# Expert up products of the second half: the high weights against high and low x in one product of 512 columns, the two halves of the bank summed on VectorE

### What does this kernel compute?

```python
def peer_ffn(x, wq, subkeys, u_tab, v_tab):
    ...
    q = (xf @ wq).astype(f32).reshape(n, PEER_HEADS, 2, PEER_HALF)
    s = jnp.einsum('nhpd,hpkd->nhpk', q, subkeys.astype(f32))
    top_s, top_i = lax.top_k(s, PEER_TOPK)
    ...
    best_s, best_j = lax.top_k(cand_s, PEER_TOPK)
    expert = jnp.take_along_axis(cand_i, best_j, axis=-1)
    gate = jax.nn.softmax(best_s, axis=-1)
    ...
    def one_block(args):
        xb, eb, gb = args
        h = jax.nn.gelu(jnp.einsum('nd,nhkd->nhk', xb, u_tab[eb], preferred_element_type=f32), approximate=False)
        return jnp.einsum('nhk,nhkd->nd', (gb * h).astype(xb.dtype), v_tab[eb])
    ...
def finish_layer(x, y_rwkv, y_attn, w_o, ln1_g, ln1_b, peer_wq, peer_subkeys, peer_u, peer_v, ln2_g, ln2_b):
    mix = jnp.concatenate([y_rwkv, y_attn], axis=-1) @ w_o
    x = layer_norm(DN_ALPHA * x + mix, ln1_g, ln1_b)
    return layer_norm(DN_ALPHA * x + peer_ffn(x, peer_wq, peer_subkeys, peer_u, peer_v), ln2_g, ln2_b)
```

### What does the change do?

In the up tiles of the second half the two pieces of x, high and low, lie in one tensor, so that one instruction can stream both: 256 columns of high and 256 of low against the high weights, into the two halves of a bank. The product of the low weights with high x is added into the first half. VectorE then adds the two halves of the bank (`join`) into a buffer `whole` in SBUF, behind its lowering of tile t+2, and ScalarE's Gelu reads this buffer and waits for it. All other tiles are as before.

```diff
--- before.py
+++ after.py
@@ -1828,16 +1828,16 @@
     x_rows = nc.dram_tensor("x_rows", [TS, D], F32, kind="Internal").ap()
     g_rest = nc.dram_tensor("g_rest", [STEPS, P, G8 * EH], F32, kind="Internal").ap()
     with ExitStack() as st:
-        y_sum, high = sbuf_both(nc, st, "pe_high", [P, KT, NY])
-        y_out, low = sbuf_both(nc, st, "pe_low", [P, KT, NY])
-        y_sum, y_out = (y[:].rearrange("p k t -> p (k t)")[:, 0:2 * D].rearrange("p (s d) -> p s d", s=2)
-                        for y in (y_sum, y_out))
-        cx.phase(peer_experts, a, o, xT, ident, x_rest, gb, ones, high, low, y_sum, y_out, g_rest, x_rows)
-
-
-def peer_experts(cx, a, o, xT, ident, x_rest, gb, ones, high, low, y_sum, y_out, g_rest, x_rows):
+        rows, pieces = sbuf_both(nc, st, "pe_pieces", [P, 2, KT, NY])
+        y_sum, y_out = (rows[:, n].rearrange("p k t -> p (k t)")[:, 0:2 * D].rearrange("p (s d) -> p s d", s=2)
+                        for n in range(2))
+        cx.phase(peer_experts, a, o, xT, ident, x_rest, gb, ones, pieces, y_sum, y_out, g_rest, x_rows)
+
+
+def peer_experts(cx, a, o, xT, ident, x_rest, gb, ones, pieces, y_sum, y_out, g_rest, x_rows):
 
     nc = cx.nc
+    high, low = pieces[:, 0], pieces[:, 1]
     SL = 4
     tiles = peer_tiles()
     NT = len(tiles)
@@ -1873,8 +1873,8 @@
         gain = [lay("gain0", [P, D])]
         rest = [sb(f"rest{s}", [P, EH, G8]) for s in range(3)]
         arena_at = -(-nc.sbuf_base // 32) * 32
-        sb("arena", [P, 4576])
-        arena = Arena(nc, "px_arena", arena_at, 4576 * 4)
+        sb("arena", [P, 4608])
+        arena = Arena(nc, "px_arena", arena_at, 4608 * 4)
 
         sk = [arena(f"sk{s}", [P, P]) for s in range(SL)]
         q = [arena(f"q{s}", [P, 3 * P]) for s in range(2)]
@@ -1904,6 +1904,7 @@
         u_x.append(arena("u_x1", [P, HALF]))
         arena.used = halves_at
         v_row.append(arena("v_row1", [P, D]))
+        whole = [arena(f"whole{s}", [P, ND]) for s in range(2)]
         arena.used = halves_at
         gain.append(arena("gain1", [P, D]))
         own_x, own_rows, own_mean = xT[:, :, ND:NY], rest[2][:].rearrange("p e t -> p (e t)"), h[0][:, 0:P]
@@ -1933,6 +1934,7 @@
         diffed, exped, chose, turned, picked = (cx.sem(f"px_{x}") for x in
                                                 ("diffed", "exped", "chose", "turned", "picked"))
         built, placed, timed, spread = (cx.sem(f"px_{x}") for x in ("built", "placed", "timed", "spread"))
+        halves_joined = cx.sem("px_halves_joined")
         rest_copied = cx.sem("px_rest_copied")
         rest_stored = [cx.sem(f"px_rest_stored{s}") for s in range(3)]
         rest_loaded = [cx.sem(f"px_rest_loaded{s}") for s in range(3)]
@@ -1959,6 +1961,7 @@
         v_tiles = [t for t, x in enumerate(tiles) if x[0] == "v"]
         nth_v = {t: n for n, t in enumerate(v_tiles)}
         nth_u = {t: n for n, t in enumerate(t for t, x in enumerate(tiles) if x[0] == "u")}
+        nth_joined = {t: n for n, t in enumerate(t for t, x in enumerate(tiles) if x[:2] == ("u", 1))}
         weighed_at, n = {}, 0
         for t in nth_u:
             if ahead[tiles[t][1]][tiles[t][2]]:
@@ -2144,15 +2147,20 @@
                     _, hf, i = tiles[t]
                     n = nth_u[t]
                     m = ahead[hf][i] * G8
-                    act.wait_ge(used, t + 1)
+                    if t in nth_joined:
+                        act.wait_ge(halves_joined, nth_joined[t] + 1)
+                        product = whole[nth_joined[t] % 2]
+                    else:
+                        act.wait_ge(used, t + 1)
+                        product = bank[t % SL]
                     if m:
                         if weighed_at[t] > 2:
                             act.wait_ge(weighed, weighed_at[t] - 2)
-                        ins = act.activation(h[weighed_at[t] % 2][:, 0:m], bank[t % SL][:, 0:m], ACT.Gelu)
+                        ins = act.activation(h[weighed_at[t] % 2][:, 0:m], product[:, 0:m], ACT.Gelu)
                     if m < ND:
                         if hf and i == 0:
                             act.wait_ge(g_lowered, 2 * G)
-                        ins = act.activation(gates[:, i, m:ND], bank[t % SL][:, m:ND], ACT.Gelu)
+                        ins = act.activation(gates[:, i, m:ND], product[:, m:ND], ACT.Gelu)
                     ins.then_inc(emptied, 1)
 
                 def spread_gates(hf, k):
@@ -2251,9 +2259,15 @@
                             pe.wait_ge(x_low, k // 4 + 1)
                         if t == KT and k % 4 == 0:
                             pe.wait_ge(x_low, 5 + k // 4)
-                        mm = split_product(pe, bank[t % SL][:, 0:n], w_high[t % 2][:, k * P:k * P + P],
-                                           w_low[t % SL][:, k * P:k * P + P], high[:, k, 0:n], low[:, k, 0:n],
-                                           k == 0, k == KT - 1)
+                        w_h, w_l = w_high[t % 2][:, k * P:k * P + P], w_low[t % SL][:, k * P:k * P + P]
+                        if t in nth_joined:
+                            pe.matmul(bank[t % SL][:, 0:2 * ND].rearrange("p (a c) -> p a c", a=2), w_h,
+                                      pieces[:, :, k, 0:ND], start=k == 0, stop=False, skip_group_check=True)
+                            mm = pe.matmul(bank[t % SL][:, 0:ND], w_l, high[:, k, 0:ND], start=False,
+                                           stop=k == KT - 1, skip_group_check=True)
+                        else:
+                            mm = split_product(pe, bank[t % SL][:, 0:n], w_h, w_l, high[:, k, 0:n], low[:, k, 0:n],
+                                               k == 0, k == KT - 1)
                     mm.then_inc(used, 1)
 
                 def down(t):
@@ -2709,6 +2723,14 @@
                         ins = v.tensor_scalar(first[k % 2][:, n, :], iota[:], picks[:, 0, tok + n:tok + n + 1],
                                               picks[:, 2, tok + n:tok + n + 1], ALU.is_equal, ALU.mult)
                     ins.then_inc(built, 1)
+
+                def join(t):
+                    n = nth_joined[t]
+                    v.wait_ge(used, t + 1)
+                    if n >= 2:
+                        v.wait_ge(emptied, freed[t - 2])
+                    v.tensor_reduce(whole[n % 2], bank[t % SL][:, 0:2 * ND].rearrange("p (a c) -> p c a", a=2), AX,
+                                    ALU.add).then_inc(halves_joined, 1)
 
                 def weigh(t):
                     _, hf, i = tiles[t]
@@ -2782,6 +2804,8 @@
                         scale_own()
                     if 0 <= t - KT < PER_HEAD * PH + 5:
                         select(t - KT)
+                    if t in nth_joined:
+                        join(t)
                     if x[0] == "u":
                         weigh(t)
                     for hf, k in after[t]:
```

### Where does the old version spend its time?

One profiled execution on the slowest core, in us unless ns is written; L12 is line 12 of the kernel. 1 busy time (PEld: TensorE's weight loads), 2 busy tenths in 40 slices (PEclk: granted clock), 3 DMA queues, 4 the chain that ended last, 5 costly groups with the idle time before them and its releaser, 6 DMA issues.

```text
span 3219.5 us, 46327 instructions
## 1 busy us (share of the span) xinstructions
PE 2889.5 (90%) x18470; PEld 2477.4 (77%) x18470; DVE 1932.8 (60%) x3369; ACT 1089.3 (34%) x1338; POOL 220.0 (7%) x296
## 2 busy tenths in 40 slices
PE   3999956999996578778999999999999999999997
PEld 2999925887873233468999999988889999977786
DVE  3344426666656565246699998866766554444555
ACT  2222211111112111123444443355555543333442
POOL 0000000000003200200000000111212110010000
PEclk7999957899897555889999999999999999999998
DMA  2444310000003601534344544589998877777553
GB/s 116 150 156 155 125 41 7 21 11 11 22 11 106 213 9 53 209 142 152 133 176 172 174 164 176 200 321 337 339 333 339 322 274 264 261 280 267 178 205 134
DMA packets 145044, 544.14 MB, mean 169 GB/s; under 512 B 25417, under 2 KB 43698, under 8 KB 113618
## 3 DMA queue, kind: packets, MB, share of 16 engines
q1 hardware_dynamic: 109394, 402.78, 35.3%
q0 software_dynamic: 26240, 105.14, 9.4%
q10 hardware_dynamic: 9216, 33.56, 2.6%
HBM read 524.53 MB, written 16.80 MB: 168 GB/s over the span
## 4 chain that ended last, share of the span: by engine, by line
PE 45%; DVE 10%; issue 1%; ACT 1%; DMA 0%; SPq 0%; ACTq 0%; DVEq 0%
PE px_bank L254 11%; PE px_bank L255 10%; PE px_bank L256 10%; PE px_pair L254 4%; PE px_pair L255 3%; PE px_pair L256 3%; DVE px_w_r L2465 3%; PE px_pair L2308 2%; PE px_pair L2345 1%; DVE px_arena_top L2514 1%; DMA px_w<-in_w_o 0%; DVE px_arena_bi L2519 0%; DVE px_arena_chosen L2577 0%; DVE px_arena_hit L2569 0%; DVE px_arena_hit L2560 0%
## 5 line engine op out<-in xcount | busy, mean ns | idle before, releaser
L2465 DVE TENSOR_TENSOR px_w_r<-px_w,px_wh 128x2048 fp32r<-128x2048 f32 x287 | 657.5, 2291 | 516.8 <-ACT px_wh L2089 513.7
L2089 ACT ACTIVATE px_wh<-px_w 128x2048 fp32r<-128x2048 f32 x287 | 549.7, 1915 | 937.7 <-PE px_bank L256 760.2
L254 PE MATMUL px_bank<-pe_high_r,px_wh 128*128 128x256 f32 (+1 forms) x2560 | 735.1, 287 | 26.5 <-DVE pe_low_r L2391 14.4
L255 PE MATMUL px_bank<-pe_low_r,px_wh 128*128 128x256 f32 (+1 forms) x2560 | 733.5, 287 | 0.0
L256 PE MATMUL px_bank<-pe_high_r,px_w_r 128*128 128x256 f32 (+1 forms) x2560 | 729.3, 285 | 0.0
L254 PEld LDWEIGHTS px_bank<-pe_high_r,px_wh 128*128 128x128 f32 x2560 | 487.5, 190 | 43.5 <-issue 25.9
L255 PEld LDWEIGHTS px_bank<-pe_low_r,px_wh 128*128 128x128 f32 x2560 | 486.3, 190 | 0.0
L256 PEld LDWEIGHTS px_bank<-pe_high_r,px_w_r 128*128 128x128 f32 x2560 | 483.8, 189 | 0.0
L254 PE MATMUL in_acc<-mixT_r,in_wh 128*128 128x304 f32 x784 | 239.2, 305 | 40.5 <-DVE in_w_r L314 40.5
L255 PE MATMUL in_acc<-x_inT_r,in_wh 128*128 128x304 f32 x784 | 238.2, 304 | 0.0
L256 PE MATMUL in_acc<-mixT_r,in_w_r 128*128 128x304 f32 x784 | 237.0, 302 | 0.0
(11 more groups left out here) (479 smaller groups left out, 4362.0 us busy)
## 6 DMA issues: line engine op xcount, KB each, us to landing
px_w<-in_peer_u SPq DMA_DIRECT2D x128, 1024.0 KB, 4.9
px_w<-in_peer_v SPq DMA_DIRECT2D x128, 1024.0 KB, 5.8
in_w<-in_w_in SPq DMA_DIRECT2D x49, 1024.0 KB, 4.8
px_w<-in_peer_wq SPq DMA_DIRECT2D x16, 1024.0 KB, 4.8
px_lay_u_x<-x_rows ACTq DMA_DIRECT2D x32, 512.0 KB, 7.0
px_arena_u_x<-x_rows ACTq DMA_DIRECT2D x32, 512.0 KB, 6.9
px_w<-in_w_o SPq DMA_DIRECT2D x15, 1024.0 KB, 4.9
pq_pages<-in_kv_pages SPq DMA_DIRECT2D x48, 256.0 KB, 6.6
```

Source lines behind the costliest of these rows:

```text
L254: pe.matmul(out, w_high, high, start=start, stop=False, skip_group_check=True)
L255: pe.matmul(out, w_high, low, start=False, stop=False, skip_group_check=True)
L2089: act.activation(w_high[t % 2][:], w[t % SL][:], ACT.Copy).then_inc(raised, 1)
L2465: v.tensor_tensor(w_low[t % SL][:], w[t % SL][:], w_high[t % 2][:], ALU.subtract) \
```

### How long did it take before?

| what | value |
| --- | --- |
| time, median of 3 runs | 3221.08 us (3220.04 to 3222.4) |
| times of the single runs | 3222.4, 3220.04, 3221.08 us |
| span of the profiled execution, first to last instruction | 3219.5 us |
| busy in the span: PE / PEld / DVE / ACT | 2889.5 / 2477.4 / 1932.8 / 1089.3 us |
| mean granted TensorE clock in the span | 0.908 of full speed |
| high, low and correction products of 256 columns into `px_bank` (L254, L255, L256) | 735.1, 733.5 and 729.3 us, 2560 each |
| VectorE lowering a tile (L2465) | 287 times, 2291 ns each |
| ScalarE raising a tile (L2089) | 287 times, 1915 ns each |
| second up pass in the trace | from about 2431 to about 2817 us |

### What was predicted before the run?

TensorE paces the second up pass, but the new order makes a loop that is longer in its first 32 tiles: +32 us, less 1 of slack and 5 gained in the other 32, +26 us. Forecast 3247 us, 8 times in 10 3231 to 3264.

### Did it help?

Change in run time: +1.0%.

The changed kernel takes 3254.72 us (median of 4 runs, 3250.92 to 3257.32); the kernel before took 3221.56 us beside it (median of 4). The ratio is 1.0101, with a 95% interval of 1.0087 to 1.0116: 33 us slower. The profiled execution took 3255.27 us, its span is 3253.1 us.

A forecast was written before the change was run, and what follows sets the result against it.

The forecast's parts named there:

- The pacing engine: Second up pass: TensorE sets the pace, 5.67 us for a tile of 48 products, and ScalarE's next raise waits for it.
- The loop in the first half: First 32 tiles of the second up pass: raise, lowering, sum and Gelu run in turn, about 6.7 us a tile, +32 us.
- 1 us of slack: First 32 tiles of the second up pass: about 1 us of slack is used up before the loop costs time.
- the hops: Loop of the second up pass, first 32 tiles: about 0.3 us a tile.
- The second half: Other 32 tiles: loop of 5.3 to 5.5 us, just under TensorE's new 5.5; gain of 0.17 us each, 5 us.
- The gain of the product: Second up pass: one product of 512 replaces two of 256, 0.344 us a block for 0.355, 11 us of TensorE time.
- The way in which the change could have been faster: Second up pass: ScalarE and VectorE find slack, the loop never ends last, all 11 us arrive, 3210 us; chance of faster 0.08.

### Why was the prediction right, and where its sum was off?

**What the outcome is due to.** The changed kernel is 33 us slower, and 28.8 us of that stand in the second up pass, because VectorE's new sum of tile t stands behind its lowering of tile t+2. The lowering waits for ScalarE's raise of t+2, Gelu of t waits for the sum, and ScalarE's raise of t+3 stands behind Gelu. Four steps that overlapped became a loop, with the spread and the sample tokens' row work inside, 6.77 us a tile in the first 32 tiles, where TensorE had needed 5.71. With the sum moved ahead of the lowering, and nothing else changed, the kernel took 3216.8 us instead of 3254.7. With the order alone put into the kernel before, through a copy of one column, it took 3237.2 us instead of 3221.9.

**The pacing engine.** The prediction said that TensorE sets the pace of the pass. Right: before, TensorE is busy 50 of 50 us there and the raise waits for it. In the changed kernel it is busy 43.25 of 50 us in the first half.

**The loop in the first half.** Forecast: 6.7 us a tile, +32 us over 32 tiles, less 1 us of slack. Measured: 6.77 us a tile, +34.1 us over the 32 intervals. The trace shows the loop in the very order that was forecast. From start to start its pieces are 1.94 us (raise), 2.21 (lowering), 0.71 (sum), 0.82 (Gelu and spread), and in turn 1.13 for the row product or 1.04 for the row sum. But the forecast's own terms do not add up to its 6.7: 1.9 (raise), 2.2 (lowering), 0.65 (sum), 0.3 (hops from engine to engine), 0.7 (Gelu and spread) and 1.15 or 1.2 for the row work make 6.9 us a tile, which would be +39 us over 32 tiles and +33 us in all. The trace has next to nothing for the hops: 0.04 us from raise to lowering, 0.03 us from sum to Gelu, and the sum starts 0.08 us before the lowering is recorded as ended. So the 6.7 came so near by luck, since the slip in adding took away about what the hops had too much; and that +33 us would have met the measured time is no merit of those terms either, as the pass itself took only 28.8 us more. The sum was priced by another VectorE addition with 512 columns of PSUM, 0.676 us, and the instruction took 0.683 us. The Trainium skill ("TensorE: Matmul & The Clock Gate", section "Architectural detail: the array is 16× 32×32, not 1× 128×128") says that ScalarE and VectorE run their queues strictly in order. The trace agrees: ScalarE sat idle 2.96 to 4.09 us ahead of Gelu with the raise of the next tile behind it.

**The second half.** Forecast: the loop falls just under TensorE's tile, and a small gain stays, 5 us. Measured: TensorE is busy all 50 of 50 us from 2700 us on, and the gain is 4.1 us. Right in kind, and 1 us too large. The raise waited for TensorE again there, in 10 of some 16 tiles and at most 1.5 us, so the loop did fall under TensorE's tile.

**The gain of the product was mis-sized.** Forecast: one block of 128 columns takes 0.344 us instead of 0.355, 11 us over 64 tiles, and a tile 5.50 us instead of 5.67. Measured, with Gelu reading the bank directly and no sum at all: 0.348 us a block, and in the first half of the pass 5.57 us a tile instead of 5.71, which would make 9.0 us over 64 tiles; by the pass as a whole it is 8.2 us. Two things were off. The long product was priced at the 0.226 us of a product of 512 columns in the down pass; in the up pass, with its columns in two pieces and the short product behind it, 0.231 us lie between the two starts, 5 us over 1024 blocks, of which the short products at 0.117 us give about 1 us back. Against that the old tile was priced too low, by about 2 us over the pass: 423 products in 50 us take in those that had begun before the stretch, and from start to start a product took 0.119 us, not 0.118 (0.357 us a block). Whether the two-part operand or the change between lengths makes the long product longer was not separated. The Trainium skill ("TensorE: Matmul & The Clock Gate", section "Back-to-back issue gap") gives N / 2.4 + 2.5 ns as the distance of isolated products at 2.4 GHz; an estimate from that page's formula is a saving of 2.5 ns on each of 1024 blocks, 2.6 us. The runs do not agree, since 8.2 us were measured: in this stream of weight loads and products one of 256 columns took 0.119 us from start to start, where the page's formula has 0.109.

**The total.** Forecast: +32 - 1 - 5 = +26 us, measured +28.8 us in the pass and +33 us in all. The loop brought 2 us more than forecast, the slack of 1 us did not show, and the second half gave back 1 us less; 1 us less stands at the two ends of the pass. In the profiled runs another 4.8 us stand outside the pass. Of those, 3.7 us are one gather that landed late at the end of the down pass ahead; that this belongs to the change is not shown. A like rest stays open for the new products: both with them alone and with the sum moved ahead, 8.2 us are saved inside the pass, but by the medians the kernels are only 6.5 and 5.1 us faster than the one before. The way in which the change could have been faster, both engines finding enough slack and the time falling to 3210 us, did not come about in this order. With the sum moved ahead of the lowering it did, at 3217 us.

### What carries over to other kernels?

Before an instruction is put into a pipelined order, follow the circle through it: which engine waits for it, what stands behind that wait, and what comes round to release the instruction again. Add up the pieces of the circle per tile and compare them with the tile of the engine that sets the pace; no engine need be full for the circle to set the end (in the first half of the pass VectorE was busy 28 of 50 us, and TensorE 43). Put work for a finished tile ahead of work that waits for a fresh one: in that place the 0.68 us of the sum were free.

### What did the runs show of the hardware?

At a granted clock of 1.00 a product of `fp32r` with its own weight load took longer from start to start than its columns at 2.4 GHz: 0.119 us for 256 columns (12 ns more), 0.227 us for 512 in the down pass (14 ns more), and 0.231 us for 512 in two pieces with a product of 256 behind it (17 ns more). VectorE's reduction of 512 PSUM columns to 256, read with the two halves interleaved, took 0.683 us, about as long as a plain addition of 512 columns (0.676 us). With the sum moved ahead 10 runs of one kernel spread from 3210.28 to 3222.05 us, so that a difference of 5 us between two kernels shows only in the medians of many runs.
